# State-space groups of a fused block: four landing places for x, decays 2 and 3 ahead of the squares, decay sums loaded in pairs

### What does this kernel compute?

```python
def step(S, inp):                       # chunks of 128 tokens in the kernel
    xi, bi, ci, ai = inp                # x scaled by dt; B, C; a = dt*A
    cum = jnp.cumsum(ai, axis=1)
    seg = cum[:, :, None] - cum[:, None, :]
    Lm = jnp.exp(jnp.where(mask, seg, -jnp.inf))          # "decays"
    cb = jnp.einsum('btgn,bsgn->btsg', ci, bi)
    y = jnp.einsum('btsg,btsge,bsgep->btgep', cb, Lm, xi)
    y = y + jnp.einsum('btgn,bgenp->btgep', ci, S) * jnp.exp(cum)[..., None]
    S_new = jnp.exp(cum[:, -1])[..., None, None] * S + jnp.einsum(
        'bsgn,bsge,bsgep->bgenp', bi, jnp.exp(cum[:, -1:] - cum), xi)
    return S_new, y
...
o_b = o_b + d_skip * xh
o_b = o_b * silu(z)
o_b = rms_norm(o_b per group) * ssm_norm_w
y_b = o_b @ w_pb
merged = sigmoid(gate_a) * y_a + sigmoid(gate_b) * y_b
```

### Which lines change?

- x gets four landing places and four semaphores: the two of `x` for j = 0 and 1, and two of the three places of `xw` for j = 2 and 3.
- The loads of x tiles 2 and 3 of group g move from the head of group g to the second part of group g-1 (behind products 4 and 5 of that group, which read those places of `xw`). Tiles 0 and 1 wait for the transposes of tiles 0 and 1 of the group before.
- ScalarE makes decays 2 and 3 right behind the filling work's first split, ahead of `square` and `root` of the group before, instead of behind `root`.
- The loads of the decay sums 4 to 7 are issued two by two: 4, 5, then an e load, an e load, then 6, 7, and the last e load; before, sums and e loads took turns.

```diff
@@ -3521,8 +3521,8 @@
 
                 for hd in range(2):
                     load_start(hd)
-                ssm.load_x(sp, 0, 0)
-                ssm.load_x(sp, 0, 1)
+                ssm.load_x(sp, 0, 0, ssm.x[:, 0])
+                ssm.load_x(sp, 0, 1, ssm.x[:, 1])
                 ssm.load_b(sp, 0)
                 rows_.sync(sp, 2)
                 for hd in range(4):
@@ -3713,15 +3713,15 @@
         self.dram, self.b, self.c, self.x, self.seg, self.states, self.e = dram, b, c, x, seg, states, e
         self.bc_in, self.s_in = (s.sem(n) for n in ("bc_in", "s_in"))
         self.e_in = [s.sem(f"e_in{n}") for n in range(3)]
-        self.x_in = [s.sem(f"x_in{n}") for n in range(2)]
+        self.x_in = [s.sem(f"x_in{n}") for n in range(4)]
         self.cum_in = [s.sem(f"cum_in{n}") for n in range(4)]
 
     def heads(self, d, g):
         return slice(32 * d + 8 * g, 32 * d + 8 * g + 8)
 
-    def load_x(self, sp, g, j):
+    def load_x(self, sp, g, j, to):
         at = P * (4 * g + j)
-        sp.dma_start(self.x[:, j % 2], self.dram["xbc"][at:at + P]).then_inc(self.x_in[j % 2], 16)
+        sp.dma_start(to, self.dram["xbc"][at:at + P]).then_inc(self.x_in[j], 16)
 
     def load_b(self, sp, g):
         sp.dma_start(self.b[:], self.dram["xbc"][2048 + P * g:2048 + P * (g + 1)]).then_inc(self.bc_in, 16)
@@ -3923,6 +3923,10 @@
         def before(g, part):
             return dense.whole(sum(FILL3[a][b][c] for a, b, c in spots if (a, b) < (g, part)))
 
+        def x_place(j):
+
+            return x[:, j] if j < 2 else xw[:, j - 2]
+
         def head(d, g):
             return slice(32 * d + 8 * g, 32 * d + 8 * g + 8)
 
@@ -3933,10 +3937,11 @@
             @block.sync
             def _(sp):
                 def load_x(g, j):
-                    n = 4 * g + j
-                    if n >= 2:
-                        sp.wait_ge(x_turned, n - 1)
-                    loads.load_x(sp, g, j)
+                    if g and j < 2:
+                        sp.wait_ge(x_turned, 4 * g + j - 3)
+                    elif g:
+                        sp.wait_ge(product_, 6 * g + j - 4)
+                    loads.load_x(sp, g, j, x_place(j))
 
                 def load_bc(g):
                     if g:
@@ -3972,11 +3977,12 @@
                 for g in range(4):
                     dense.sync_gates(sp, pieces_by(g - 1, 1, 2) if g else 0)
                     dense.sync(sp, before(g, 0))
-                    load_x(g, 2)
-                    load_x(g, 3)
                     if g:
                         for j in range(2, 4):
                             load_gate(g - 1, j)
+                    else:
+                        load_x(0, 2)
+                        load_x(0, 3)
                     dense.sync_gates(sp, pieces_by(g, 0, 0))
                     if g < 3:
                         load_bc(g + 1)
@@ -3985,13 +3991,16 @@
                     dense.sync_gates(sp, pieces_by(g, 0, 2))
                     dense.sync_gates(sp, pieces_by(g, 0, 4))
                     dense.sync(sp, before(g, 1))
+                    if g < 3:
+                        load_x(g + 1, 2)
+                        load_x(g + 1, 3)
                     load_cum(g, 4)
+                    load_cum(g, 5)
                     load_e(g, 3)
-                    load_cum(g, 5)
                     load_e(g, 4)
                     load_cum(g, 6)
+                    load_cum(g, 7)
                     load_e(g, 5)
-                    load_cum(g, 7)
                     dense.sync_gates(sp, before(g, 1))
                     dense.sync(sp, pieces_by(g, 1, 0))
                     dense.sync_gates(sp, pieces_by(g, 1, 0))
@@ -4068,14 +4077,14 @@
                     fill(g, 0, 0)
                     for j in range(4):
                         n = 4 * g + j
-                        pe.wait_ge(x_in[j % 2], 16 * (n // 2 + 1))
+                        pe.wait_ge(x_in[j], 16 * (g + 1))
                         if j >= 2:
                             pe.wait_ge(x_scaled, 8 * g + 2 * (j - 1))
                         elif g:
                             pe.wait_ge(read, 8 * g)
                         for c in range(4):
                             at = slice(c * P, (c + 1) * P)
-                            last = nc.tensor.transpose(ps[:, 4 + j % 2, at], x[:, j % 2, at], core.ident[:])
+                            last = nc.tensor.transpose(ps[:, 4 + j % 2, at], x_place(j)[:, at], core.ident[:])
                         last.then_inc(x_turned, 1)
                         if j == 1:
                             fill(g, 0, 1)
@@ -4168,17 +4177,17 @@
                     if g:
                         act.wait_ge(product_, 6 * g)
                     a.activation(b_tok[:].rearrange("p c n -> p (c n)"), ps[:, 2], ACT.Copy).then_inc(b_copied, 1)
-                    decay(g, 0)
+                    for n in range(2):
+                        decay(g, n)
                     dense.scalar(act, before(g, 0))
-                    decay(g, 1)
+                    for n in range(2, 4):
+                        decay(g, n)
                     dense.scalar(act, pieces_by(g, 0, 0))
                     if g:
                         square(g - 1)
                     dense.scalar(act, pieces_by(g, 0, 1))
                     if g:
                         root(g - 1)
-                    decay(g, 2)
-                    decay(g, 3)
                     dense.scalar(act, pieces_by(g, 0, 3))
                     if g:
                         high_parts(g - 1)
```

### Where does the old version spend its time?

One profiled execution on the slowest core, in us unless ns is written; L12 is line 12 of the kernel. 1 busy time (PEld: TensorE's weight loads), 2 busy tenths in 40 slices (PEclk: granted clock), 3 DMA queues, 4 the chain that ended last, 5 costly groups with the idle time before them and its releaser, 6 DMA issues. The chain is left out here.

```text
span 3610.3 us, 44469 instructions
## 1 busy us (share of the span) xinstructions
PE 3267.8 (91%) x17672; PEld 2608.8 (72%) x17672; DVE 2137.9 (59%) x2499; ACT 1255.7 (35%) x1906; POOL 1368.4 (38%) x625
## 2 busy tenths in 40 slices
PE   7999998999898899988999988979988758789997
PEld 5778776888766678966888767657876546568885
DVE  6586775888755575344747474867964667531012
ACT  4333433323244323233323342333433444332222
POOL 3434453444332234334444343326631223234442
PEclk9999998999999999999999999989999979899998
DMA  3223353464332246353444233423234545422321
GB/s 116 88 88 126 117 189 113 161 246 154 120 115 82 93 134 167 112 176 134 136 156 139 63 121 100 144 79 125 98 111 128 158 143 172 129 76 85 108 85 67
DMA packets 237261, 447.05 MB, mean 124 GB/s; under 512 B 59792, under 2 KB 119888, under 8 KB 230272
## 3 DMA queue, kind: packets, MB, share of 16 engines
q1 hardware_dynamic: 229984, 433.73, 37.4%
q10 hardware_dynamic: 7072, 10.49, 0.8%
HBM read 394.78 MB, written 49.37 MB: 123 GB/s over the span
## 5 line engine op out<-in xcount | busy, mean ns | idle before, releaser
L356 POOL TENSOR_TENSOR third_feed_lo<-third_feed_raw,third_feed_hi 128x1024 fp32r<-128x1024 f32 (+3 forms) x191 | 449.7, 2357 | 811.9 <-ACT third_feed_hi L349 794.0
L356 POOL TENSOR_TENSOR second_feed_lo<-second_feed_raw,second_feed_hi 128x1024 fp32r<-128x1024 f32 (+3 forms) x182 | 405.6, 2230 | 667.0 <-ACT second_feed_hi L349 637.8
L356 POOL TENSOR_TENSOR first_feed_lo<-first_feed_raw,first_feed_hi 128x1024 fp32r<-128x1024 f32 (+4 forms) x182 | 398.8, 2195 | 563.3 <-ACT first_feed_hi L349 553.4
L273 PE MATMUL shared_ps<-third_h_hi,third_feed_hi 128*128 128x512 f32 (+1 forms) x776 | 324.6, 418 | 59.1 <-ACT lgate_rows_out L869 11.9
L275 PE MATMUL shared_ps<-third_h_hi,third_feed_lo 128*128 128x512 f32 (+1 forms) x776 | 312.6, 403 | 0.0
L274 PE MATMUL shared_ps<-third_h_lo,third_feed_hi 128*128 128x512 f32 (+1 forms) x776 | 312.5, 403 | 0.0
L349 ACT ACTIVATE third_feed_hi<-third_feed_raw 128x1024 fp32r<-128x1024 f32 (+3 forms) x191 | 190.7, 1001 | 288.3 <-PE ffn_low L275 79.1
L349 ACT ACTIVATE second_feed_hi<-second_feed_raw 128x1024 fp32r<-128x1024 f32 (+3 forms) x182 | 173.9, 956 | 210.8 <-PE ffn_low L275 70.8
L349 ACT ACTIVATE first_feed_hi<-first_feed_raw 128x1024 fp32r<-128x1024 f32 (+4 forms) x182 | 168.6, 929 | 212.2 <-PE mixer_acc L275 81.9
L273 PE MATMUL mixer_acc<-first_h_hi,first_feed_hi 128*128 128x512 f32 x544 | 222.6, 409 | 14.4 <-DVE first_h_lo L428 10.2
L273 PEld LDWEIGHTS shared_ps<-third_h_hi,third_feed_hi 128*128 128x128 f32 (+1 forms) x776 | 152.1, 196 | 107.5 <-issue 66.6
(11 more groups left out here) (763 smaller groups left out, 7995.2 us busy)
## 6 DMA issues: line engine op xcount, KB each, us to landing
third_feed_raw<-in_stream SPq DMA_DIRECT2D x156, 512.0 KB, 3.5
second_feed_raw<-in_stream SPq DMA_DIRECT2D x130, 512.0 KB, 3.5
first_feed_raw<-in_stream SPq DMA_DIRECT2D x120, 512.0 KB, 3.4
ffn_ada_w<-in_w_ada SPq DMA_DIRECT2D x48, 1024.0 KB, 5.3
shared_seg<-scratch_cum SPq DMA_DIRECT2D x32, 512.0 KB, 7.4
scratch_gates<-mixer_gate ACTq DMA_DIRECT2D x32, 256.0 KB, 2.1
mix_gin<-scratch_gates SPq DMA_DIRECT2D x32, 256.0 KB, 3.2
first_feed_raw<-in_stream SPq DMA_DIRECT2D x28, 256.0 KB, 3.0
```

The costliest lines, as they stand in the source:

```text
L273: nc.tensor.matmul(out, w_hi, x_hi, start=start, stop=False)
L356: eng.tensor_tensor(self.lo[:, p % self.cut, :n], self.raw[:, p % self.deep, :n], self.hi[:, p % self.cut, :n].bitcast(F32), ALU.subtract) ...
```

### What were the times without the change?

| | before |
|---|---|
| time, median of 3 runs | 3604.33 us |
| the profiled execution's own time | 3612.13 us |
| its span | 3610.3 us |
| PE busy over the span | 3267.8 us (91%) |
| DVE, POOL, ACT busy | 2137.9, 1368.4, 1255.7 us |
| the four groups (2784 to 3110 us of the span): PE busy | 235.1 of 326 us |
| the same stretch: DVE, ACT, POOL busy | 228.2, 155.5, 82.4 us |
| mean granted clock of the whole execution | 0.952 |

### What did the forecast say?

The prediction took the groups to be bound by a chain passing between engines, not by one engine. Its terms 6 + 7 + 4 = 17 us, counted as 15 for overlap, took 3604 to 3589 us, range 3574 to 3603.

### Did it help?

Change in run time: -0.21%.

The changed kernel took 3598.47 us (median of 20 runs, 3589.69 to 3606.41), the kernel before 3605.89 us beside it (20 runs, 3600.9 to 3611.52): ratio 0.9979, 95% interval 0.9972 to 0.9985, so about 7.6 us less, half of the 15 us forecast. The time lies in the stated range (3574 to 3603 us), but the gain of 0.21% belongs to the case "within 0.3%", which had been given a chance of 0.29.

What follows compares the result with a forecast made beforehand.

Steps and rivals of the forecast that it cites:

- within 0.3%: Forecast case that the changed kernel's time stays within 0.3% of the kernel before; chance 0.29.
- The chain passes between engines: In the groups no one engine binds; TensorE waits 18.7 us for x and 23.3 us for unmasked odd decays.
- Early x, of which 6 us would be kept: Early x ends TensorE's 18.7 us wait, but only 6 us is kept over the three later groups, about 2 in group 2.
- Early decays, 7 us: Decays 2 and 3 fill ScalarE's idle time before the squares: 5 us gained in group 1, 2 us in the others.
- Low parts: In group 1 the low parts, which took 9.52 us beside GpSimd, get free of it in part.
- Paired sums, 4 us: Decay 5 of group 1 comes forward by most of ScalarE's 7.84 us wait; decays 6, 7 still wait; 1 us a group.
- The sum: Over the groups, 6 + 7 + 4 = 17 us, of which 15 are taken off 3604 for overlap: 3589 us.
- The strongest way to the other side: Early x and paired sums crowd transfers of weights and e; each later group loses 5 us on e tiles: 3619 us.

### Why was the prediction wrong in its largest step?

The forecast was 3589 us, 15 us less than before; the change gave 7.6 us. The main cause of what was measured is the order of the decay sums (what ScalarE needs for each decay): with their loads two by two alone the kernel took 3598.03 us, 9 us less than before, as much as the whole change. Early x gave 5 us alone (3601.47 us). The early decays gave nothing alone (ratio 1.0003) and cost 8 us beside the other two: without them the kernel took 3590.32 us, 15.5 us less than before. That the time still fell into the stated range is luck: a gain that was not there, and a cost in its place, were partly made up by a term that was put too small.

- **The chain passes between engines, and more than x holds it: right.** TensorE's 18.7 us of waiting for x went away entirely, and 11.7 us came back as waiting for the weighed inputs. Group 2, with the longest wait (12.2 us), became 0.2 us shorter.
- **Early x, of which 6 us would be kept: right in kind, and in size as far as the interval tells (2 to 8 us).** VectorE finished scaling early and then waited 5.23 us in group 2 for the tiles of the gating, which came last in SyncE's queue, as argued. Early x alone gave 5 us. With the gating tiles issued ahead of the e tiles (the factors for what is put out from the states) the weighing of group 2 began 3 us sooner and the kernel took 3595.55 us, but the 3 us were gone by the reciprocal that VectorE makes for the norm later in that group, and the four groups took 322.8 us against 324.2.
- **Early decays, 7 us: this step failed.** It said that decays 2 and 3 stood in front of ScalarE's weight split of group 1, so that without them there the split and the loads of weights would come 7 us forward. The split of the kernel before came right behind the decays, at 43.5 us into group 1, with no wait shown, and that was read as being held by them. In fact its weights were only issued at 39.4 us, by a queue that had stood for the gates' tiles; the decays filled the time of the load. Freed of the decays the split waited 7.77 us for the weights and came at 43.8 us. The step also took ScalarE's idle time ahead of the squares for free. It is, for ScalarE; but it shifted the splits in front of it and set what GpSimd does next, and that fell on the gating: a multiply took 2.72 us instead of 0.69 in groups 1 and 2. With GpSimd's mask held back in the changed kernel, the one in group 2 took 0.69 us again, but the four groups took 324.4 us, no less than in the changed kernel (324.2), so what the contention costs in time is not shown. A further cost is read from the traces and was not tried by itself: the Exp table load of 1.28 us, which had been hidden in the advance of the states, came in front of decay 4 of groups 1 to 3. The page "ScalarE activation tables: per-element evaluation and per-set limits" of the Trainium skill (section "What a function is on this engine") puts a switch between sets at 1283 ns; the trace agrees, 1.28 us each time.
- **Why the decays cost nothing alone and 8 us in company** is only argued: with the sums one by one ScalarE waited 7.84 us for the sum of decay 5 in group 1 anyway, so a table load ahead of decay 4 was covered; with x late, VectorE waited for scaled x while GpSimd worked. With the early decays alone the mask was over before the gating of group 2 began, and both multiplies took 0.69 us. Both covers went with the other two parts.
- **Low parts (the second half of the split of a group's output) freed of GpSimd: not where it was said, but in group 2.** In group 1, from which the 9.52 us were taken, they still took 9.02 us, since GpSimd's masks wait there for its half of the weight split, which had not moved. In group 2 they took 2.49 us instead of 4.66, but the gating had paid the same 2 us earlier.
- **Paired sums, 4 us: right mechanism, less than half the size.** The forecast had 1 us in each group, with decays 6 and 7 waiting as before. But the sum of decay 5 had stood behind an e load that waited up to 8.6 us for its place. In the kernel with the pairs alone decay 5 of group 1 came 9.3 us earlier, decay 6 came 5.9 us earlier, and TensorE's wait for odd masks fell from 23.3 to 14.1 us. The gain came in groups 1 and 3, which were 5.9 and 4.7 us shorter. The term was 9 us.
- **The sum** was 6 + 7 + 4 less 2 for overlap. By the runs it is 5 for x, 9 for the pairs and 8 lost to the decays beside them, 6 in all, against 7.6 measured: a cost of 8 us had been taken for a gain of 7, while the pairs were put 5 us too low.
- **The strongest way to the other side,** crowding of the e tiles, did not come: VectorE waited 8.0 us in all for e tiles in the groups before, and 5.3 us after.

### What carries over to other kernels?

- An instruction that starts right behind another on its engine is not proved to be held by it. Look where its other inputs were issued: if they landed about then, moving the work ahead frees nothing, as the weight split at 43.5 and 43.8 us into group 1 shows.
- Before idle time of one engine is filled, see what its output releases elsewhere and beside what that will run; here GpSimd's work beside multiplies of VectorE that read two tiles lengthened these from 0.69 to 2.72 us.
- A load in a queue that is issued in order waits for the places of all loads ahead of it. Put what starts a long chain ahead of a load whose place comes free late; here two sums ahead of an e load that waited up to 8.6 us were worth 9 us.

### What did the runs show of the hardware?

- A VectorE multiply of two 128x512 tiles in SBUF took 0.69 us alone and ended about 0.55 us after GpSimd's instruction when it was begun beside it (2.72 us, in groups 1 and 2 of the changed kernel). Three of them in a row begun under one mask took 4.05 instead of 1.88 us. The profile shows this as a longer instruction and not as a wait.
- The mask of GpSimd took 2.34 us alone and 2.82 us in group 2 of the changed kernel, where it began while an earlier operation of VectorE (0.74 us) ran.
- A change from the square root to the exponential took ScalarE one table load of 1.28 us; the exponential began right behind it.
- The granted clock of TensorE was lowest over the group with the longest single wait: 0.79 of full speed before and 0.77 after over group 2 (waits of 12.2 and 12.1 us), and 0.86 to 0.89 over the others. With the wait for x gone it was not higher, and TensorE waited as long for the weighed inputs.
